# Host-side layouts for weights, activations and caches in an eight-core transformer layer kernel

## The edit

All weights arrive as contiguous chunks in the order in which the ring takes them, so one casting load is one piece of 8 KB (float32) per partition instead of eight rows of 1 KB. The prompt's and the sample's x arrive a second time, feature-major, and are loaded straight into `xb`, one transfer for a tile; the transposes of x leave TensorE. The memory tokens arrive feature-major too. Cached keys and memory keys arrive with the head dimension on the partitions and are used as they land; cached values carry a column of ones, which replaces the one-column matmuls for the softmax sums. The new keys and new memory keys are computed feature-major, stored so, and turned on the host. The projections of the memory tokens follow q, k and v instead of preceding them. The loads and the preparation of the constants move from the start into the first feed-forward network (before its units 6 and 20), and the gating weights arrive transposed. Arithmetic types are unchanged.

```diff
@@ -144,29 +144,18 @@
...
-    def dn_and_xT(f, t, new):
...
-        start, step = (len(d), 0) if t == SMP else (5, 5)
-        out = d[:start]
-        for b in range(blocks(new)):
-            out += [(("xT", new, b), 0.7)] + d[start + step * b:start + step * (b + 1)]
-        return out + d[start + step * blocks(new):]
-
     if before is not None:
-        units += gu(2, before) + dn_and_xT(2, before, after)
-    if p < 0:
-        units += [(("xT", after, b), 0.7) for b in range(blocks(after))]
+        units += gu(2, before) + dn(2, before)
...
         for i, u in enumerate(g):
+            if p < 0 and i in (6, 20):
+                units.append((("consts" if i == 6 else "setup",), 0.01))
             units.append(u)
             if i % 2 == 1 and last:
                 units.append(last.pop(0))
-        units += [(("xf", after), 0.01)] + dn_and_xT(1, after, tile(1) if p < 0 else None) + [(("lna", 0, after), 0.01)]
+        units += [(("xf", after), 0.01)] + dn(1, after) + [(("lna", 0, after), 0.01)]
...
@@ -215,24 +204,16 @@
                                 ("lnc", 3, 1.5), ("lne", 3, 1.5)):
             add((kind, gi, t, b), follow=follow)
 
-    if t < SMP and t % NQ == 0:
-        for b in range(2):
-            add(("mx", t, b), 0.3)
-        for j in range(4):
-            add(("mk", t, j))
-            if j > 0:
-                add(("mkT", t, j - 1))
-        for j in range(4):
-            add(("mv", t, j))
-            if j == 0:
-                add(("mkT", t, 3))
     for j in range(2):
         add(("wq_", t, j), 0.3)
     for j in range(2):
         add(("wk_", t, j), 0.3)
     for j in range(2):
         add(("wv_", t, j), 0.3)
-        add(("kT", t, j), 0.3)
+    if t < SMP and t % NQ == 0:
+        for k in ("mk", "mv"):
+            for j in range(4):
+                add((k, t, j))
     for k in ("wu_", "wg_"):
         for j in range(2):
             add((k, t, j))
@@ -242,11 +223,8 @@
         add(("mix", t, 0), 1.0)
         add(("qbd", t), 2.0)
         for b in range(NSMP):
-            add(("sk", t, b, 0), 0.8)
             for jp in range(17):
-                if jp < 15:
-                    add(("sk", t, b, jp + 1), 0.8)
-                add(("ss", t, b, jp), 0.8)
...
@@ -340,18 +316,15 @@
...
     xp = din("xp", [NSEQ, SEQ, D])
+    xpT = din("xpT", [NSEQ * NQ, 128, KC, TT])
     xsm = din("xsm", [128, D])
-    ck = din("ck", [NSMP, PAST, 512])
-    cv = din("cv", [NSMP, PAST, 512])
-    cmk = din("cmk", [NSMP, NMEM, D])
-    cmv = din("cmv", [NSMP, NMEM, D])
-    mp = din("mp", [NSEQ, NMEM, D])
-    wsrc = {
-        "gu1": din("w_gu1", [D, 2 * DFF]), "dn1": din("w_dn1", [DFF, D]), "win": din("w_in", [D, 2560]),
-        "wout": din("w_out", [D, D]), "wq": din("w_q", [D, D]), "wk": din("w_k", [D, D]),
-        "wv": din("w_v", [D, D]), "wo": din("w_o", [D, D]), "gu2": din("w_gu2", [D, 2 * DFF]),
-        "dn2": din("w_dn2", [DFF, D]),
-    }
+    xsT = din("xsT", [128, KC, 128])
+    ckT = din("ckT", [NSMP, 4, 128, 4096])
+    cv1 = din("cv1", [NSMP, 4, 128, 4128])
+    cmkT = din("cmkT", [NSMP, 128, 2048])
+    cmv1 = din("cmv1", [NSMP, 128, 2056])
+    mpT = din("mpT", [NSEQ, 128, KC, NMEM])
+    wsrc = {w: din("w_" + w, [n, 128, SLOTW]) for w, n in W_NCH.items()}
...
@@ -640,12 +583,6 @@
                                 lin = 4 * (u - pr) + n
                                 if 0 <= lin < 4 * NFC:
                                     down(unit, f, t, lin, pr)
-                    elif kind == "xT":
-                        _, t, b = unit
-                        buf, _ = xn_of(0, ("x", t, b))
-                        ps = take(dbank, ("xT", t, b), [("xTb", t, b)])
-                        pe.wait_ge("xc", t, b)
-                        transpose_in(ps, buf, 8).then_inc(*M.inc("xT", ("xT", t, b)))
                     elif kind == "lnc":
                         norm_transpose(dbank, unit)
                     yield unit
@@ -715,42 +653,32 @@
...
                 def wait_x():
+                    pe.wait_ge("setup")
+                    pe.wait_ge("pool_init")
                     pe.wait_ge("lncb", 0, t, NB - 1)
...
-                    if kind == "mx":
-                        b = unit[2]
-                        ps = take(mbank, ("mxT", t, b), [("mxb", t, b)])
-                        pe.wait_ge("mxc", t, b)
-                        src = stage[:, st_slot(("mx", t, b)), :].bitcast(BF16)
-                        transpose_in(ps, src, 8).then_inc(*M.inc("mem_t", ("mxT", t, b)))
-                    elif kind in ("mk", "mv"):
...
-                    elif kind == "mkT":
+                    if kind == "mk":
                         j = unit[2]
-                        ps = take(mbank, ("mkT", t, j), [("memk", t, j)])
-                        pe.wait_ge("m_in", "wk", t, j)
-                        for c in range(2):
-                            for b in range(2):
-                                op = e.transpose(out=half(ps)[:, c * 256 + b * 128:c * 256 + (b + 1) * 128], in_=kb[j % 2][:, b, c * 128:(c + 1) * 128], identity=identb[:])
-                        op.then_inc(*M.inc("mem_t", ("mkT", t, j)))
+                        pe.wait_ge("memx", t)
+                        s, i = weights("wk", j)
+                        ps = take(mbank, ("mk", t, j), [("m_st", "wk", t, j)])
+                        for ol in range(2):
+                            for kc in range(KC):
+                                op = e.matmul(ps[:, ol * 256:(ol + 1) * 256], lhsT=s[:, kc * 256 + ol * 128:kc * 256 + (ol + 1) * 128], rhs=memx[:, kc, :],
+                                              start=kc == 0 and ol == 0, stop=kc == KC - 1, skip_group_check=True)
+                        op.then_inc(*M.inc("mk", ("mk", t, j), done_with(unit, i)))
+                    elif kind == "mv":
+                        j = unit[2]
+                        pe.wait_ge("memx", t)
+                        token_major(unit, "wv", j, [slice(0, 128), slice(128, 256)], lambda kc: memx[:, kc, :], [(("mv", t, j), [("m_st", "wv", t, j)])])
                     elif kind == "wq_":
                         j = unit[2]
                         feature_major(unit, t, "win", j, lambda kc: x[:, kc, 0:T], wait_x, [(("q", t, 2 * j + ol), ("qT", t, 2 * j + ol)) for ol in range(2)])
                     elif kind == "wk_":
                         j = unit[2]
-                        token_major(unit, "win", 2 + j, full, lambda kc: x[:, kc, :], [(("k", t, j, pr), [("k_st", t, j, pr)]) for pr in range(pairs(t))])
-                    elif kind == "kT":
-                        j = unit[2]
-                        ps = take(mbank, ("kTp", t, j), [("kT", t, j)])
-                        pe.wait_ge("kb", t, j, pairs(t) - 1)
-                        for hl in range(2):
-                            for b in range(NB):
-                                op = e.transpose(out=half(ps)[:, hl * T + b * 128:hl * T + (b + 1) * 128], in_=kb[j % 2][:, b, hl * 128:(hl + 1) * 128], identity=identb[:])
-                        op.then_inc(*M.inc("kTp", ("kTp", t, j)))
+                        feature_major(unit, t, "win", 2 + j, lambda kc: x[:, kc, 0:T], wait_x, [(("k", t, 2 * j + ol), ("k_st", t, 2 * j + ol)) for ol in range(2)])
...
@@ -872,33 +800,24 @@
...
-                if kind == "sk":
-                    _, _, b, jp = unit
-                    c = b * 4 + jp // 4
-                    ps = take(mbank, ("skT", b, jp), [("kc", b, jp)], bank=4 + jp % 2)
-                    pe.wait_ge("kci", c)
-                    for jj in range(2):
-                        for h in range(4):
-                            n = jj * 4 + h
-                            op = e.transpose(out=half(ps)[:, n * 128:(n + 1) * 128], in_=kcs[:, c % 2, jp % 4 * 2 + jj, h * 128:(h + 1) * 128], identity=identb[:])
-                    op.then_inc(*M.inc("sample_t", ("skT", b, jp)))
...
-                        ps = take(mbank, ("sS", b, jp), [("sE", b, jp)], bank=3)
+                        ps = take(mbank, ("sS", b, jp), [("sE", b, jp)], bank=3 + jp % 2)
...
-                        pe.wait_ge("kc", b, jp)
+                        c = b * 4 + jp // 4
+                        pe.wait_ge("kci", c)
...
                                 n = jj * 4 + h
-                                op = e.matmul(ps[:, n * 64:(n + 1) * 64], lhsT=kcT[jp % 2][:, n, :], rhs=qbd[:, h, b, :], start=False, stop=True, skip_group_check=True)
+                                op = e.matmul(ps[:, n * 64:(n + 1) * 64], lhsT=kcs[:, c % 2, jp % 4 * 2 + jj, h * 128:(h + 1) * 128], rhs=qbd[:, h, b, :], start=False, stop=True, skip_group_check=True)
                         op.then_inc(*M.inc("sS", ("sS", b, jp)))
...
@@ -917,9 +836,8 @@
...
                                 P, o = Pt[0][k % 2][:, n * 64:(n + 1) * 64], h % 2 * 129
-                                e.matmul(o_bank[h // 2][0:64, o:o + 128], lhsT=P, rhs=vcs[:, c % 2, k % 4 * 2 + jj, h * 128:(h + 1) * 128],
```

(175 more changed lines are left out.)

240 lines of the change are left out of this document (71 added, 169 removed).

## The program it belongs to

```python
# x: (B,T,1024); per layer, ALPHA = 2 ** 0.25
x <- LN1(ALPHA*x + 0.5 * (silu(x@Wg) * (x@Wu)) @ Wdn)       # D_FF 2816
q, k, v, gu, gv = split(x @ W_in)                           # 5 x 512 columns
A  = diff_attention(q, k_all, v_all)                        # 4 heads, two softmax maps of 64, ALiBi
G  = gelu(gu) * (tril(W_s) @ LN(gelu(gv)) + b)              # chunks of 128 positions
x <- LN2(ALPHA*x + concat(A, G) @ W_out)
x <- LN3(ALPHA*x + CrossAttn(x, mem_k, mem_v) @ W_o)        # 4 heads of 256, 256 memory tokens
x <- LN4(ALPHA*x + second SwiGLU half step)
# prompt: 16 x 2048 tokens, mem_k/mem_v = mem_prompt @ W_k / W_v
# sample: 32 x 32 tokens behind 4096 cached keys and values, cached memory keys and values
# returned: y, and the new k, v, mem_k, mem_v, gmlp v rows, all float32
```

## Where the time went without the edit

| what | value |
|---|---|
| median of 3 runs | 3966.94 us (3960.05 to 3972.13) |
| profiled execution, span of the slowest core | 3958.3 us |
| spans of the eight cores | 3924.4 to 3958.3 us |
| PE busy | 3332.1 us (84%) |
| PEld, DVE, ACT, POOL busy | 54%, 42%, 31%, 6% |
| chain that ended last | PE 64%, DMA 16%, DVE 9%, issue 6%, ACT 4% |
| PE busy, 0 to 30 us and 30 to 60 us | 2.17 us, 15.74 us |
| PE busy, granted clock, DMA share, 150 to 200 us | 25.97 us, 0.80, 1.10 |
| the same, 250 to 300 us | 24.40 us, 0.69, 0.95 |
| the same, 350 to 400 us | 28.79 us, 0.75, 0.56 |
| the same, 2060 to 2100 us (sample tile) | 37.41 us, 0.96, 1.02 |

### Its profile

How to read it: one execution, slowest core, us unless ns; L and a number is a source line. 1 busy time by engine, 2 the same in 40 slices (tenths; PEclk the granted TensorE clock), 3 DMA queues, 4 the chain that set the end, 5 groups by cost and what they waited for, 6 DMA issues and landing times.

```text
span 3958.3 us, 67477 instructions; the slowest of 8 cores (3924.4 to 3958.3 us)
## 1 busy us (share of the span) xinstructions
PE 3332.1 (84%) x24818; PEld 2130.1 (54%) x25044; DVE 1676.7 (42%) x3408; ACT 1218.5 (31%) x2143; POOL 217.7 (6%) x273
## 2 busy tenths in 40 slices
PE   5666798899998986786999867899899989976988
PEld 2343464547564743474575554465556555643565
DVE  2132543474446442453324333553555345521553
ACT  1022223332443244322332223224332443245210
POOL 1111111100000000000001000000000000000000
PEclk9887899999999997898999988999999999975999
DMA  9999589955534440259898785345345434420444
GB/s 157 216 174 187 122 202 215 201 165 171 155 113 142 168 131 33 85 175 255 200 207 184 202 256 170 124 170 160 123 155 171 150 118 144 165 86 1 144 155 133
DMA packets 267687, 621.76 MB, mean 157 GB/s; under 512 B 19492, under 2 KB 139300, under 8 KB 258664
## 3 DMA queue, kind: packets, MB, share of 16 engines
q1 hardware_dynamic: 154936, 519.62, 39.9%
q0 software_dynamic: 112432, 97.81, 18.3%
HBM read 625.76 MB, written 89.39 MB: 181 GB/s over the span
## 4 chain that ended last, share of the span: by engine, by line
PE 64%; DMA 16%; DVE 9%; issue 6%; ACT 4%; POOL 1%; DVEq 0%; SPq 0%; ACTq 0%; POOLq 0%
PE ps L633 26%; PE ps L663 12%; PE ps L702 9%; PE ps L690 5%; DMA sb_ring<-w_gu 3%; PE ps L827 3%; PE ps L844 2%; DMA scr_gu<-sb_ring 2%; ACT sb_P L1201 2%; DMA sb_xn<-xp 2%; DVE sb_r L1249 1%; PE ps L612 1%; PE ps L920 1%; DMA sb_ring<-w_in 1%; DMA sb_ring<-scr_gu 1%
## 5 line engine op out<-in xcount | busy, mean ns | idle before, releaser
L633 PE MATMUL ps<-sb_xb,sb_ring 128*128 128x512 bf16 (+1 forms) x6134 | 1357.5, 374 | 145.2 <-DVE sb_sg L1263 58.0
L633 PEld LDWEIGHTS ps<-sb_xb,sb_ring 128*128 128x128 bf16 x6336 | 593.2, 101 | 786.2 <-issue 236.9
L663 PE MATMUL ps<-sb_ring,sb_hT 128*128 128x256 bf16 x5808 | 689.3, 275 | 64.1 <-DVE sb_r L1226 24.1
L663 PEld LDWEIGHTS ps<-sb_ring,sb_hT 128*128 128x128 bf16 x5808 | 559.5, 99 | 151.0 <-issue 80.9
L1031 ACT ACTIVATE sb_sg<-ps 128x512 f32<-128x512 f32 (+1 forms) x396 | 222.4, 562 | 1023.4 <-PE ps L633 970.2
L1263 DVE SCALAR_TENSOR_TENSOR sb_sg<-sb_sg,ps 128x512 f32<-128x512 f32 (+1 forms) x396 | 252.8, 642 | 601.2 <-ACT sb_sg L1031 601.1
L1268 DVE TENSOR_TENSOR sb_hT<-ps,sb_sg 128x512 bf16<-128x512 f32 (+1 forms) x396 | 252.3, 645 | 421.5 <-PE ps L633 419.5
L1201 ACT ACTIVATE sb_P<-ps,sb_alibi 128x256 bf16<-128x256 f32 (+3 forms) x688 | 351.2, 559 | 251.4 <-PE ps L827 251.3
L1226 DVE SCALAR_TENSOR_TENSOR sb_r<-ps,sb_r 128x512 f32<-128x512 f32 (+1 forms) x272 | 181.6, 670 | 415.5 <-PE ps L663 308.0
L702 PE MATMUL ps<-sb_ring,sb_mr 128*128 128x256 bf16 x2368 | 273.0, 278 | 35.0 <-DMA sb_ring<-w_v 18.1
L702 PEld LDWEIGHTS ps<-sb_ring,sb_mr 128*128 128x128 bf16 x2368 | 234.2, 100 | 71.6 <-issue 39.6
(11 more groups left out here) (174 smaller groups left out, 2270.7 us busy)
## 6 DMA issues: line engine op xcount, KB each, us to landing
sb_ring<-scr_gu SPq DMA_DIRECT2D x352, 512.0 KB, 4.0
sb_ring<-scr_dn SPq DMA_DIRECT2D x176, 512.0 KB, 4.0
sb_ring<-scr_win SPq DMA_DIRECT2D x80, 512.0 KB, 5.3
sb_gb<-lng SPq DMA_DIRECT2D x36, 1024.0 KB, 7.6
sb_ring<-w_gu POOLq DMA_DIRECT2D x44, 512.0 KB, 16.3
scr_gu<-sb_ring SPq DMA_DIRECT2D x44, 512.0 KB, 7.9
sb_r<-xp SPq DMA_DIRECT2D x32, 512.0 KB, 8.6
y_p<-sb_r SPq DMA_DIRECT2D x32, 512.0 KB, 2.9
```

Source lines behind the costliest of these rows:

```text
L633: op = e.matmul(ps[:, 0:T], lhsT=s[:, c:c + 128], rhs=src[:, kc, 0:T], start=kc == 0, stop=kc == KC - 1)
L663: op = e.matmul(acc[pr][:, b % 2 * 256:b % 2 * 256 + 256], lhsT=hT[:, fc, b * 128:(b + 1) * 128], rhs=s[:, lin % 8 * 256:lin % 8 * 256 + 2 ...
```

## Expected

Transfers were taken to bound most of the first 560 us and TensorE elsewhere, with DMA limiting the sample tile's gain. 75 + 28 + 21 + 12 + 50 = 186 us gave 3781 us, clock 11 us more: 3770 us, 8 in 10 between 3690 and 3840.

## On the chip

Run time went down by 2.7%.

The changed kernel took 3856.13 us (median of four), the one before 3969.53 us beside it; the ratio is 0.973 with a 95% interval of 0.9709 to 0.975. That is about 110 us less (107 by the ratio, 113 by the medians), where 197 us were forecast, and above the forecast range, which ended at 3840 us.

What follows compares the result with a forecast made beforehand.

Steps and rivals of the forecast that it cites:

- Contiguous weight chunks: First 560 us: casting loads in long packets move 35.66 MB at 164 GB/s, 82 us less, of which 75 us counted.
- Sample tile: Sample tile: 89 us of TensorE work goes, but DMA queues busy 305 of 360 us cap the gain; 50 us counted.
- Start: Kernel start: constants and the transpose of x leave, so the first matmul comes about 28 us earlier.
- Transposes of x and of the new keys: TensorE outside the start: 21 us of the 84.0 us token transposes go, plus 12 us for key and memory-key transposes.
- Granted clock: In the start, a busier TensorE should hold a higher granted clock (0.69 and 0.75 in stretches), some 11 us.
- The rival that the prediction named as strongest: Casting queue gains nothing from long packets; x loads hold up eight tiles, 51 against 33 us: 3985 us; slower 0.02.

## Review

### Why the prediction was right in direction and wrong in size

The forecast was 3770 us, a gain of 197 us, and 110 us came. Both large terms counted time that one resource would be relieved of as time gained. In both places the bytes through the DMA engines went on binding: the contiguous weights raised them by only 6% in the first pass (25 us, not 75), and in the loop over the cached keys they stayed as they were (11 us in the sample tile, not 50).

**Contiguous weight chunks, forecast 75 us: 25 us.** This is the first step that failed. The prediction took the casting queue's packet time (53.4% of the engines' time over the first 560 us) as time on the engines that goes away when packets get faster, and that was to shrink by 82 us at the rate of the cache loads. The packets did get faster (152 GB/s of packet time over these 560 us, against 119 before and 164 forecast). With the old weight layout alone put back into the changed kernel the median core (the median of the eight in the trace) lost only 25.3 us (29 us by the kernel's times, 3884 against 3855 us). From 60 to 120 us the casting queue ran at 115 GB/s of its packet time with 1 KB source rows and at 147 GB/s with 8 KB ones, but the two queues' shares added up to 114% with the short packets and to 102% with the long ones: packets of one queue ran beside those of the other, so the slowness of short packets was largely hidden. The bytes through all engines rose from 200 to 212 GB/s. The rows that told it stood in the profile of before: a DMA share of 1.10 to 1.20 from 60 to 200 us (start:end us, PE, PEld, DVE, ACT, POOL busy, granted clock, DMA share, GB/s).

```profile
60.00:90.00 30.00, 26.19 (x119) 11.57 (x121) 11.04 (x16) 4.59 (x8) 6.11 (x7) 1.00 1.15 188
90.00:120.00 30.00, 22.86 (x90) 9.36 (x90) 7.59 (x11) 3.58 (x6) 4.38 (x5) 0.89 1.20 202
120.00:150.00 30.00, 20.98 (x93) 8.68 (x94) 7.70 (x12) 3.58 (x6) 5.88 (x7) 1.00 1.18 206
150.00:200.00 50.00, 25.97 (x201) 20.22 (x200) 4.40 (x7) 2.05 (x2) 9.55 (x13) 0.80 1.10 229
...
0.00:560.00 560.00, 380.22 (x2376) 229.56 (x2400) 181.84 (x390) 111.44 (x191) 73.05 (x94) 0.89 0.88 175
```

A share above 1 says that packet time can't be added up and subtracted. The last line shows a second fault of the step: it said that TensorE idles in most of this stretch and the transfers bound it, but TensorE was busy for 380 of the 560 us, and from 350 to 450 us the DMA share was only 0.46.

The Trainium skill, page "DMA: Bandwidth & Descriptors", section "Issuing engines are not separate DMA queues", says that transfers issued by any engine run on the same 16 DMA engines and interleave. The trace agrees: from 60 to 120 us a weight load landed in 10.9 us instead of 17.0 with the old layout, and the store of a chunk, on another queue, in 12.4 us instead of 8.2.

**Sample tile, forecast 50 us: 11 us.** This was the second step that failed, and it cost the most after the first. 89 us of TensorE busy time went, and the loop over the cached keys went on taking 254 us on the slowest core (252.8 to 250.8 us in the median over the cores). Putting that work back as idle instructions, without any bytes, cost 6 us from the beginning of the sample tile to the end; halving the cached bytes and leaving every matmul cut the loop from 254 to 202 us, and the time from the beginning of the tile to the end by 57 us. The casting loads of the caches bind this loop. The prediction had seen the limit but measured it over too long a stretch: 85% from 1940 to 2300 us, which left 55 us of room, while the loop itself stood at 0.99 from 1900 to 2140 us and what follows at 0.67 from 2150 to 2300 us. The room was outside of the loop, and the removed work inside.

```profile
1900.00:2140.00 240.00, 232.55 (x2666) 161.37 (x2683) 74.59 (x128) 79.17 (x117) 16.99 (x31) 0.99 0.99 204
...
2150.00:2300.00 150.00, 124.68 (x1006) 82.85 (x1014) 54.44 (x121) 28.89 (x58) 7.91 (x11) 0.95 0.67 191
```

**Start, forecast 28 us: 14 us.** The step took an earlier first matmul as that much gained. The first matmul did come 31 us earlier (48.1 to 17.1 us). But the stage behind it is bound by bytes, and with the constants and x again behind the first weight chunks, where the first matmul came at 33.7 us, the phase ended only 0.8 us later and the kernel was as fast. What is left as the source of the 14 us is that the DMA engines no longer stood half idle (share 0.50 from 30 to 60 us, some 15 us) while x went through two small buffers and TensorE; the old path of x was not put back by itself.

**Transposes of x and of the new keys, forecast 33 us: about 15 us.** The busy time went as priced (token transposes 84.0 to 60.8 us). In the stretches where only this differs, the median core gained 10.3 us from 849 to 1796 us and 4.3 us from 2504 to 3933 us, and traces of the same code differ by as much as 8 us, so this is a rough figure. That a small matmul's busy time is not its price was tried in the sample loop: with half the cached bytes, when TensorE was busy all the time there, 89 us of extra busy time cost 43 us. Over that loop PE's busy time as a whole rose by just those 43 us (201.3 to 244.3 us), so the rest of the 89 us overlapped with other matmuls. The Trainium skill, page "Perfetto Trace Analysis", section "Identifying the Most-Contended Engine", says that matmul busy time is a poor measure of how near TensorE is to its limit. The trace agrees: with half the cached bytes, matmuls filled the middle of the loop entirely both without and with the extra work, while weight loads filled 60% of it (108.5 of 180 us) without and 70% (153.8 of 220 us) with it.

**What the forecast did not have: 12 us at the memory tokens.** Between 2329 and 2445 us the median core gained 12.0 us, in the tile that starts the second sequence. There TensorE had waited 12.6 us for memory tokens to transpose; now they land feature-major and their projections come behind q, k and v. This is read from the traces and was not tried by itself, so its cause is argued and not shown.

**Granted clock, forecast 11 us: nothing.** It was 0.930 on average before and 0.926 after, each on the slowest core. From 250 to 300 us it was 0.69 before and 0.66 after, and TensorE stayed about as idle there (24.4 and 25.8 us busy of 50). In the middle of the loop over the cached keys it even fell, from 0.99 with TensorE busy for 232.6 of 240 us to 0.91 with it busy for 201.9, and the 128x256 matmuls of the down projection took 297 ns there instead of 273.

The rival that the prediction named as strongest, no gain from long packets and x loads that hold tiles up, did not come: its first half was partly true (25 us came of 75), but on the slowest core TensorE waited for x only once in the whole run, for 17.1 us at its start.

The terms as measured, 25 + 14 + 11 + 15 + 12 = 77 us, account for most of the median core's 91.9 us. Of the rest, 7.5 us came between the end of the first gate/up phase and 849 us beyond what the weight layout explains, and 5.0 us between 2236 and 2329 us; their cause stays open. The 25 us were measured by a run that changed only the weight layout, and two runs show what binds the sample tile; the sizes of the other terms are read from one trace of each kernel. The slowest core gained about 10 us more than the median one by the spans, which also stays open.

### What to carry over

Take a stage's limit from windows that hold that stage alone; an average over the next stage hides that two resources are full at once, and then removing the work of one gains nothing. Price a change of DMA layout by the bytes per second through all queues, not by one queue's packet time, above all where the DMA share passes 1. Where loads bind a stage, an earlier first matmul is worth only the transfer time that was idle before.

### What the runs showed of the hardware

- Casting loads from float32 to bfloat16 reached 147 GB/s of destination bytes in the first pass (packets of 3.6 KB on average) and 169 GB/s in the loop over the caches (7.3 KB; 29.62 MB in 70.2% of 250 us, in the lines below, after, 1820 to 2070 us). Counting what was read (twice that) and the other queue's bytes, the first pass moved 2 x 6.74 + 5.91 = 19.4 MB from 60 to 120 us, 323 GB/s at the HBM side, and the loop over the caches 2 x 29.62 + 19.67 = 78.9 MB in 250 us, 316 GB/s. The two stages, with different mixes of loads and stores, stop at about the same rate. The Trainium skill, page "DMA: Bandwidth & Descriptors", section "Where 436 GB/s comes from", puts the HBM side's limit at about 358 GB/s per core; both are 88 to 90% of that. Whether HBM or the DMA engines set the limit here was not tried.

```profile
q0 software_dynamic: 4045, 29.62, 70.2%
q1 hardware_dynamic: 5377, 19.67, 25.7%
```

- Source rows of 1 KB instead of 8 KB cost 6% of the bytes per second when a second queue was active beside them, though their packet time per byte was 27% longer.
- 1,024 small TensorE instructions with 89 us of busy time cost 43 us in a loop that TensorE bound, and 6 to 9 us in one that loads bound.
